# Two feed-forwards and an input projection in plain fp32 instead of three fp32r products of high and low parts

**Profiler page.** How to read it: one execution, slowest core, us unless ns; L and a number is a source line. 1 busy time by engine, 2 the same in 40 slices (tenths; PEclk the granted TensorE clock), 3 DMA queues, 4 the chain that set the end, 5 groups by cost and what they waited for, 6 DMA issues and landing times. The chain is left out here.

```text
span 3091.3 us, 31912 instructions
## 1 busy us (share of the span) xinstructions
PE 2528.8 (82%) x12833; PEld 1711.2 (55%) x12833; DVE 1033.8 (33%) x2117; ACT 622.1 (20%) x1017; POOL 50.4 (2%) x134
## 2 busy tenths in 40 slices
PE   5969999698565799689576999989695768989996
PEld 2358888498553699678453334333385634333342
DVE  3233345335654256526623011110256521111112
ACT  0042234344120145311101111111121001111111
POOL 0000000000420000000000000000000000000000
PEclk8989999899787999899797999999897969999998
DMA  9813132134001344050034999999420047999995
GB/s 341 323 60 109 55 130 103 55 137 177 1 1 41 109 162 167 30 198 28 1 110 147 392 390 391 393 393 396 146 103 1 1 177 285 390 392 396 393 394 220
DMA packets 270364, 597.76 MB, mean 193 GB/s; under 512 B 11676, under 2 KB 24295, under 8 KB 269543
## 3 DMA queue, kind: packets, MB, share of 16 engines
q1 hardware_dynamic: 269958, 594.06, 52.3%
q10 hardware_dynamic: 288, 2.10, 0.2%
HBM read 592.98 MB, written 3.15 MB: 193 GB/s over the span
## 5 line engine op out<-in xcount | busy, mean ns | idle before, releaser
L124 DVE TENSOR_TENSOR n_w_low<-weights,n_w_high 128x512 fp32r<-128x512 f32 (+1 forms) x376 | 250.2, 669 | 394.2 <-ACT n_w_high L118 394.1
L137 PE MATMUL ps<-n_NH,n_w_high 128*128 128x256 f32 (+1 forms) x1056 | 345.2, 327 | 32.9 <-DVE n_w_low L124 32.9
L137 PE MATMUL ps<-n_NL,n_w_high 128*128 128x256 f32 (+1 forms) x1056 | 344.7, 326 | 0.0
L137 PE MATMUL ps<-n_NH,n_w_low 128*128 128x256 f32 (+1 forms) x1056 | 344.6, 326 | 0.0
L118 ACT ACTIVATE n_w_high<-weights 128x512 fp32r<-128x512 f32 (+1 forms) x376 | 230.1, 615 | 417.6 <-PE ps L137 412.2
L2323 PE MATMUL ps<-weights,ex_hT 128*64 128x512 f32 x1024 | 226.8, 594 | 24.9 <-ACT ex_hT L2369 24.9
L2298 PE MATMUL ps<-more,XT 128*64 128x512 f32 x1024 | 226.8, 595 | 23.5 <-DMA more<-in_moe_w_up 23.5
L137 PEld LDWEIGHTS ps<-n_NH,n_w_high 128*128 128x128 f32 x1056 | 202.4, 192 | 50.7 <-DVE n_w_low L124 34.2
L2298 PE MATMUL ps<-weights,XT 128*64 128x512 f32 x1024 | 226.8, 595 | 0.0
L137 PEld LDWEIGHTS ps<-n_NL,n_w_high 128*128 128x128 f32 x1056 | 202.4, 192 | 16.4
L137 PEld LDWEIGHTS ps<-n_NH,n_w_low 128*128 128x128 f32 x1056 | 202.3, 192 | 16.5
(11 more groups left out here) (518 smaller groups left out, 3276.7 us busy)
## 6 DMA issues: line engine op xcount, KB each, us to landing
weights<-in_moe_w_gate SPq DMA_DIRECT2D x64, 2048.0 KB, 14.9
more<-in_moe_w_up SPq DMA_DIRECT2D x64, 2048.0 KB, 19.1
weights<-in_moe_w_down SPq DMA_DIRECT2D x64, 2048.0 KB, 17.9
weights<-in_w_in SPq DMA_DIRECT2D x20, 2048.0 KB, 8.0
weights<-in_mod_w SPq DMA_DIRECT2D x18, 2048.0 KB, 16.8
weights<-in_ffn_w_gate SPq DMA_DIRECT2D x10, 2048.0 KB, 7.7
weights<-in_ffn_w_up SPq DMA_DIRECT2D x10, 2048.0 KB, 7.8
weights<-in_ffn_w_down SPq DMA_DIRECT2D x8, 2048.0 KB, 7.8
```

The source lines that it names most:

```text
L124: dve.tensor_tensor(low, self.source(q), high.bitcast(F32), ALU.subtract).then_inc(self.low_ready, 1)
L137: ins = pe.matmul(out, a, b, start=(first and i == 0), stop=(last and i == 2))
```

**Old kernel.**

| what | us |
|---|---|
| median of 3 runs (lowest, highest) | 3098.7 (3095.01, 3104.17) |
| span of the profiled execution | 3091.3 |
| TensorE busy, matmuls | 2528.8 (82%) |
| VectorE busy | 1033.8 (33%) |
| ScalarE busy | 622.1 (20%) |
| first feed-forward, first to last matmul | 189.2 to 551.3 |
| input projection, first matmul | 585.9 |
| second feed-forward, first to last matmul | 1082.7 to 1274.5 |

**Reference program.**

```python
def modulate(x, shift, scale):
    return x * (1.0 + scale) + shift

def swiglu(x, wg, wu, wd):                       # wg, wu: 1024 x 2816; wd: 2816 x 1024
    return (jax.nn.silu(x @ wg) * (x @ wu)) @ wd

def half_ffn(h, shift, scale, gate, wg, wu, wd):
    return h + 0.5 * gate * swiglu(modulate(rms_norm(h), shift, scale), wg, wu, wd)
...
# between the two half_ffn: p = modulate(rms_norm(h), ...) @ w_in      # w_in: 1024 x 6144
```

**Patch.** Both feed-forwards and the input projection multiply fp32 by fp32, one matmul for each product, tile by tile: all products of one PSUM bank follow each other, and the bank is handed on as soon as it is done, where before the four banks of a group grew together. The splits of weights, norm output and hidden activations are gone, with their buffers. In the input projection each bank is also handed to its reader and back one by one.

```diff
-class SplitTiles:
...
-    def upper(self, act, q):
-        n, k = self.tiles[q][:2]
-        if k == 0:
-            self.ring.arrived(act, n)
-        if q >= self.DEPTH:
-            act.wait_ge(self.tile_used, q - self.DEPTH + 1)
-        act.activation(self.parts(q)[0], self.source(q), ACT.Copy).then_inc(self.high_ready, 1)
-    def lower(self, dve, q):
-        dve.wait_ge(self.high_ready, q + 1)
-        high, low = self.parts(q)
-        dve.tensor_tensor(low, self.source(q), high.bitcast(F32), ALU.subtract).then_inc(self.low_ready, 1)
-    def products(self, pe, q, outs, first, last, tokens_out=False):
-        n, k, K, cols = self.tiles[q]
-        pe.wait_ge(self.low_ready, q + 1)
-        high, low = self.parts(q)
-        for j, (out, x_high, x_low) in enumerate(outs):
-            c = slice(0, cols) if tokens_out else slice(j * P, (j + 1) * P)
-            for i, (w, x) in enumerate(((high, x_high), (high, x_low), (low, x_high))):
-                w = w[:, c]
-                a, b = (x, w) if tokens_out else (w, x)
-                ins = pe.matmul(out, a, b, start=(first and i == 0), stop=(last and i == 2))
-            if j == 0 and k == K - 1:
-                ins.then_inc(self.ring.used, 1)
-        ins.then_inc(self.tile_used, 1)
...
                 act.wait_ge(scaled, d + 1)
                 for s in range(W // T):
                     v = N[:, d, s * T:(s + 1) * T]
-                    ins = act.activation(v, v, ACT.Identity, scale=modv[:, s, (part + 1) * DT + d:(part + 1) * DT + d + 1],
-                                         bias=modv[:, s, part * DT + d:part * DT + d + 1])
-                ins.then_inc(act_step, 1)
-                if d:
-                    act.wait_ge(act_step, d)
-                    act.activation(NH[:, d - 1, 0:W], N[:, d - 1, 0:W], ACT.Copy).then_inc(high_ready, 1)
-            act.wait_ge(act_step, DT)
-            act.activation(NH[:, DT - 1, 0:W], N[:, DT - 1, 0:W], ACT.Copy).then_inc(high_ready, 1)
+                    act.activation(v, v, ACT.Identity, scale=modv[:, s, (part + 1) * DT + d:(part + 1) * DT + d + 1],
+                                   bias=modv[:, s, part * DT + d:part * DT + d + 1])
 
         @block.tensor
         def _(pe):
@@ -383,28 +316,20 @@
             step(dve.reciprocal(rstd[:], rstd[:]))
             for d in range(DT):
                 dve.tensor_tensor(N[:, d, 0:W], H[:, d, 0:W], rstd[:], ALU.mult).then_inc(scaled, 1)
-            for d in range(DT):
-                dve.wait_ge(high_ready, d + 1)
-                dve.tensor_tensor(NL[:, d, 0:W], N[:, d, :], NH[:, d, 0:W].bitcast(F32), ALU.subtract)
...
         @block.tensor
         def _(pe):
             for g in range(GROUPS):
+                cols = P * len(tiles_of(g))
                 for u in range(2):
-                    if g:
-                        pe.wait_ge((silu_ready, hid_ready)[u], 4 * g)
-                    for k in range(DT):
-                        outs = [(ps[:, 4 * u + j, 0:W], NH[:, k, 0:W], NL[:, k, 0:W]) for j in range(len(tiles_of(g)))]
-                        W_.products(pe, (2 * g + u) * DT + k, outs, k == 0, k == DT - 1)
+                    ring.arrived(pe, base + 2 * g + u)
+                    w = ring.view(base + 2 * g + u, DT, cols)
+                    for i in tiles_of(g):
+                        if g:
+                            pe.wait_ge((silu_ready, hid_ready)[u], i - 3)
+                        for k in range(DT):
+                            ins = pe.matmul(ps[:, 4 * u + i % 4, 0:W], w[:, k, (i % 4) * P:(i % 4 + 1) * P],
+                                            N[:, k, 0:W], start=(k == 0), stop=(k == DT - 1))
+                        if i != tiles_of(g)[-1]:
+                            ins.then_inc((gate_made, up_made)[u], 1)
+                    ins.then_inc(ring.used, 1)
             for half in range(2):
                 pe.wait_ge((silu_ready, hid_ready)[half], FT)
-                for k in range(FT):
-                    r = half * FT + k
-                    pe.wait_ge(hid_low_ready, r + 1)
-                    outs = [(ps[:, 4 * half + d, 0:W], hid_high[:, r % 4, :], hid_low[:, r % 4, :]) for d in range(4)]
-                    W_.products(pe, GATED + r, outs, k == 0, k == FT - 1)
+                for c, (a, b) in enumerate(PARTS):
+                    n = base + 2 * GROUPS + 3 * half + c
+                    ring.arrived(pe, n)
+                    w = ring.view(n, b - a, CH)
+                    pe.wait_ge(hid_ready, b)
+                    for d in range(4):
+                        for f in range(a, b):
+                            ins = pe.matmul(ps[:, 4 * half + d, 0:W], w[:, f - a, d * P:(d + 1) * P], hid[:, f, :],
+                                            start=(f == 0), stop=(f == FT - 1))
+                        if c == 2 and d < 3:
+                            ins.then_inc(out_made, 1)
+                    ins.then_inc(ring.used, 1)
 
         @block.scalar
         def _(act):
-            for q in range(len(W_)):
-                W_.upper(act, q)
-                g, at = divmod(q, 2 * DT)
-                if q < GATED and at == DT + 4:
-                    act.wait_ge(tile_used, (2 * g + 1) * DT)
-                    if g:
-                        act.wait_ge(hid_ready, 4 * g)
-                    for i in tiles_of(g):
-                        act.activation(sg[:, i % 4, :], ps[:, i % 4, 0:W], ACT.Silu).then_inc(silu_ready, 1)
-                if q >= GATED:
-                    r = q - GATED
-                    act.wait_ge(hid_ready, r % FT + 1)
-                    act.activation(hid_high[:, r % 4, :], hid[:, r % FT, :], ACT.Copy).then_inc(hid_high_ready, 1)
+            for g in range(GROUPS):
+                for i in tiles_of(g):
+                    if i == tiles_of(g)[-1]:
+                        act.wait_ge(ring.used, base + 2 * g + 1)
+                    else:
+                        act.wait_ge(gate_made, i - g + 1)
+                    if i >= 4:
+                        act.wait_ge(hid_ready, i - 3)
+                    act.activation(sg[:, i % 4, :], ps[:, i % 4, 0:W], ACT.Silu).then_inc(silu_ready, 1)
 
         @block.vector
         def _(dve):
-            def add_output(half):
-                dve.wait_ge(tile_used, GATED + (half + 1) * FT)
-                for d in range(4):
-                    m = 4 * half + d
-                    for s in range(W // T):
-                        v = H[:, m, s * T:(s + 1) * T]
-                        dve.scalar_tensor_tensor(v, ps[:, m, s * T:(s + 1) * T],
-                                                 modv[:, s, part * DT + m:part * DT + m + 1], v, ALU.mult, ALU.add)
-
-            for q in range(len(W_)):
-                W_.lower(dve, q)
-                if q >= GATED:
-                    r = q - GATED
-                    dve.wait_ge(hid_high_ready, r + 1)
-                    dve.tensor_tensor(hid_low[:, r % 4, :], hid[:, r % FT, :], hid_high[:, r % 4, :].bitcast(F32),
-                                      ALU.subtract).then_inc(hid_low_ready, 1)
-                g, at = divmod(q - 2 * DT, 2 * DT)
-                if 0 <= g < GROUPS and at == 4:
-                    dve.wait_ge(tile_used, (2 * g + 2) * DT)
-                    for i in tiles_of(g):
-                        dve.wait_ge(silu_ready, i + 1)
-                        dve.tensor_tensor(hid[:, i, :], sg[:, i % 4, :], ps[:, 4 + i % 4, 0:W],
-                                          ALU.mult).then_inc(hid_ready, 1)
-                if q == GATED + FT + 4:
-                    add_output(0)
-            add_output(1)
+            for g in range(GROUPS):
+                for i in tiles_of(g):
+                    if i == tiles_of(g)[-1]:
+                        dve.wait_ge(ring.used, base + 2 * g + 2)
+                    else:
+                        dve.wait_ge(up_made, i - g + 1)
+                    dve.wait_ge(silu_ready, i + 1)
+                    dve.tensor_tensor(hid[:, i, :], sg[:, i % 4, :], ps[:, 4 + i % 4, 0:W],
+                                      ALU.mult).then_inc(hid_ready, 1)
+            for m in range(DT):
+                if m % 4 == 3:
+                    dve.wait_ge(ring.used, base + 2 * GROUPS + 3 * (m // 4 + 1))
+                else:
+                    dve.wait_ge(out_made, m - m // 4 + 1)
+                for s in range(W // T):
+                    v = H[:, m, s * T:(s + 1) * T]
+                    dve.scalar_tensor_tensor(v, ps[:, m, s * T:(s + 1) * T],
+                                             modv[:, s, part * DT + m:part * DT + m + 1], v, ALU.mult, ALU.add)
...
         @block.tensor
         def _(pe):
             for c, (kind, _) in enumerate(WIN_KINDS):
-                if c >= 2:
-                    pe.wait_ge(dve_out if by_dve[c - 2] else act_out, by_dve[:c - 1].count(by_dve[c - 2]))
                 W = 2 * T if kind in ("f0", "f1") else T
-                for k in range(DT):
-                    if kind == "v":
```

(119 more changed lines are left out.)

**Effect.** The kernel now needs 4.6% more time.

| | us |
|---|---|
| before, median of the runs beside it | 3101.4 (3095.0 to 3104.3) |
| after, median | 3242.6 (3238.9 to 3244.6) |
| ratio after to before | 1.0462, 95% interval 1.0446 to 1.0477 |
| profiled execution after, span | 3236.7 (before 3091.3) |
| busy after: TensorE, VectorE, ScalarE | 2696.2, 737.2, 355.0 (before 2528.8, 1033.8, 622.1) |

The kernel is 4.6% slower, about 141 us. VectorE and ScalarE lost 297 and 267 us of work, and TensorE gained 167 us.

The account below looks back on a forecast made before the run. The prediction took TensorE, through the price of a product, to bound the three changed stages: 3098.7 + 171 (dearer products) - 19 (work given back between stages) = 3250 us, 3236 to 3265 us in 8 of 10 cases.

Parts of the forecast that it names:

- TensorE sets the time of the three stages: Both feed-forwards and input projection: TensorE is full, splitting runs ahead, so removing it inside a stage gives nothing.
- The size of that term: Dearer fp32 products in the three stages: +95 us first feed-forward, +38 input projection, +38 second feed-forward, together +171 us.
- The rival, that the two records of a plain fp32 matmul overlap in dense code: Three stages: a product costs one record's time, stages shrink about 275 us, kernel near 2805 us; chance of faster 0.02.
- Time given back between stages: Between stages, while TensorE idles: norm copies, last subtraction, first weight split and bank-by-bank additions, together -19 us.
- The 1 us that was forecast for the end of the input projection: End of input projection: outputs finished bank by bank, only the last bank's additions follow the last matmul, some 1 us.
- that nothing else moves: Rest of the kernel, second block included: the sum 3098.7 + 171 - 19 has no term for it.

**Why the prediction was right on the cause, and what its sum left out.**

**TensorE sets the time of the three stages: right.** In both feed-forwards and in the input projection, the forecast was, splitting on ScalarE and VectorE runs ahead, so that only the price of a product counts. With all but the first splits of each stage left out and the three fp32r products kept, the first feed-forward, the projection and the second feed-forward took 361.7, 171.3 and 191.5 us against 361.8, 171.4 and 191.5: nothing. With all splits kept and one plain fp32 matmul for a product they took 455.9, 209.5 and 229.5 us, as after the change, and the kernel 3260.1 us. The main cause of the 141 us is therefore the price of a product on TensorE: 0.858 us instead of 0.68 us for 512 columns, 0.432 instead of 0.36 us for 256.

**The size of that term: right.** +95, +38 and +38 us were forecast, +171 in all, from the pace of the fp32r products and of plain fp32 matmuls elsewhere in the kernel before. Measured in the profiles: +93.8, +37.8 and +38.4, +170.0 in all. That a plain fp32 matmul stands as two records, each with a pace of its own, carried it: 528 products of 512 columns times (2 x 0.429 - 0.68) = 94 us. The Trainium skill, in FP8 and Floating Point Precision, section TensorE Precision Notes, has true fp32 take four passes through the array. The trace agrees: an fp32r matmul starts 0.227 us after the one before it at 512 columns and 0.120 us at 256, so 256 columns cost it 0.107 us, and a plain fp32 product of 256 columns takes 0.432 us, four times that.

**The rival, that the two records of a plain fp32 matmul overlap in dense code (2805 us): wrong.** The dense stages after have them 0.429 and 0.216 us apart.

**Time given back between stages: right in kind and size.** Forecast: -19 us, from the norm's copies and subtractions, the first weight split and additions done bank by bank. Measured: -6.4, -9.0, -4.3 and -1.1, -20.8 us. Putting the norm's split back lengthened the three gaps ahead of the matmul stages by 5.0, 5.0 and 2.9 us, so 12.9 of the 20.8 us are that; how the rest divides between the first weight split and the additions was not taken apart. In the norm behind the first feed-forward the change leaves VectorE 0.88 us of additions behind the last matmul instead of 3.23 us. The 1 us that was forecast for the end of the input projection came too: from the start of its last matmul to the first ScalarE instruction behind it, 2.44 us became 1.59 us. It does not show in the length of the stretch up to the merge (248.8 and 248.6 us), because the mixers in it took 0.6 us longer in that profile.

**The step that failed: that nothing else moves.** The sum 3098.7 + 171 - 19 = 3250 us held the second block, which the change does not touch, for constant. The kernel before had 3101.4 us beside the runs of after, and 3101.4 + 170.0 - 20.8 = 3250.6 us, so 8 us of the measured 3242.6 us are in neither term. With all splits kept and plain fp32 products it was the same: 3097.6 us beside it plus 170 us in the stages make 3268 us, and it took 3260.1 us. In the profiles the time is missing in the second block. From the final norm of the first block on, it took 1814.4 and 1817.5 us in two profiles of the kernel before, and 1804.3, 1804.7 and 1801.6 us in one profile each of the three kernels with plain fp32 ahead of it, 10 to 16 us less. (The two profiled spans differ by 145.4 us = 170.0 - 20.8 - 10.1 - 0.2 + 6.5; the last is from the modulation, whose end lay between 152.0 and 158.5 us in six profiles whatever the kernel.)

Why the second block was shorter stays open. In its first layer the output projection took 31.9 us at a granted clock of 0.93 after, and 33.4 us at 0.88 before, and the first gather of the experts 6.8 us at 1.00 and 8.5 us at 0.80. But these are 3 us of the 10, and they do not follow the change: in the second layer, which runs the same code, the kernel after had 33.4 us at 0.88 and 8.5 us at 0.80 again, and one profile of the kernel before had 31.5 us at 0.96 for that output projection. With one or two profiles of a kernel, and runs of one kernel up to 15 us apart (3243.9 to 3259.2 us with the norm's split put back), it is shown that this part was not constant, and not that the change shortens it.

**What to carry to other kernels.**

Where TensorE is full and other engines have room, three fp32r products of high and low parts are cheaper than one plain fp32 matmul, by 21% at 512 columns (0.68 against 0.858 us) and 17% at 256 (0.36 against 0.432), as measured here with a weight load for each matmul, and the 564 us of work on the two engines with room that it takes (297 on VectorE, 267 on ScalarE) cost only the 13 us or so that stand alone in the norms and a few more between the stages. Price such a change by the start-to-start time of dense rows, and count how many records a source-level matmul leaves, before looking at how much busy time it removes elsewhere. When a part of the computation is left out of an experiment, look for later stages whose length depends on values, and read the answer from the stretch ahead of them.

**What the runs showed of the hardware that was not expected.**

- A short fp32r matmul carries a fixed cost: at full clock the starts lie 0.227 us apart for 512 columns and 0.120 us for 256 (a third of 0.68 and of 0.36 us); they differ by 0.107 us, which leaves 0.013 us per matmul beside its columns. For plain fp32 records (0.429 and 0.216 us, differing by 0.213) it is 0.003 us. So three fp32r products lose part of their advantage at 256 columns. For the plain records this is near the fixed 2.5 ns per matmul that the Trainium skill has in TensorE: Matmul & The Clock Gate, section "Wait — 56ns, not 53.3ns?"; the fp32r records here show five times as much, and for them the measurement decides.
- Code that is the same instruction for instruction need not take the same time twice. The second block took 1801.6 to 1817.5 us in five profiles, and the same gather of 32 matmuls took 8.5 us at a granted clock of 0.80 or 6.8 us at 1.00; in the kernel after, one execution had 6.8 us in its first layer and 8.5 us in its second. To compare such stretches, they have to start and end with the same instructions: the first expert stage, cut so, moved 367 and 368 GB/s in the two profiles of before and 369 after, in 514.2, 512.7 and 511.6 us.
